# Page attention of a decoder step: the probabilities of the preceding unit are turned after one third of a unit's scores, its values are taken after two thirds

## The chip, the cores and the metric

The kernel runs on one core of a Trainium2 chip. The metric is the device time of one execution in microseconds (us), the median over several runs. The profile is one further execution, recorded by the hardware profiler.

In the rows, PE is TensorE (matrix multiply), PEld its weight loads, DVE is VectorE, ACT is ScalarE, POOL is GpSimd and SP is SyncE, which only issues transfers here.

## What is computed

The program is one layer of a decoder step for a prompt of 1024 tokens and for 8 sample requests. The change touches one stage only: for each request, 8 query heads attend over 8192 cached rows of 288 numbers (256 of the latent, 32 of the rotary part), which lie in pages of 128 rows that a page table names. Cut to that stage, the reference is:

```
def page_step(carry, pages):
    rows = cache[layer, pages]
    logits = jnp.einsum('bqhc,bkc->bqhk', qc, rows).astype(jnp.float32) * MLA_SCALE
    return update(carry, logits, rows[..., :MLA_KV_LORA]), None

def update(carry, logits, vals):
    m, l, acc = carry
    m_new = jnp.maximum(m, jnp.max(logits, axis=-1))
    corr = jnp.exp(m - m_new)
    p = jnp.exp(logits - m_new[..., None])
    l = l * corr + jnp.sum(p, axis=-1)
    acc = acc * corr[..., None] + jnp.einsum('bqhk,bkc->bqhc', p, vals.astype(jnp.float32))
    return (m_new, l, acc)
```

The kernel doesn't carry the maximum along. It takes the maximum, the sum and the weighted rows of every unit (below) for itself and joins them behind the stage.

## The kernel before

The page stage works in 32 units (`NU`), four for each request (`UPB`). A unit is 16 pages' worth of rows, 2.36 MB, spread over 128 partitions. Five engines each run their own program in order and meet at semaphores:

- **POOL** issues one indirect transfer (a gather) per unit, L1185, into one of four row buffers. From unit 4 on it first waits until the values of the unit four before are taken (`valued`), since these read the same buffer.
- **DVE** turns the rows of a unit in three pieces (`turn`, L1294, a stream transpose), k = 0, 1, 2, into `mla_rt`. Each waits until TensorE has used that piece of the unit before. The order on DVE is: pieces 0 and 1 of unit u+1, then the maximum of unit u (`row_max`, L1302, and its negative, L1304), then piece 2 of unit u+1. The maximum waits until all three thirds of the scores of u are made (`used[CG - 1]`).
- **PE** makes the scores of unit u in three thirds (`score`, L1201), turns the probabilities of unit u-1 (`turn_probs`, L1213), and multiplies them with the rows of unit u-1 (`value`, L1224). `turn_probs` waits for the probabilities (`probs`), `value` for their copy out of PSUM (`p_copied`).
- **ACT** copies the turned probabilities (`copy_probs`, L1267), makes the probabilities of unit u once its maximum is there (`exp`, L1259, and the read of its sum), copies the values (`copy_values`, L1272) and lays out the queries of unit u+2 (L1253).
- **SP** stores the record of each unit.

A third of a unit's scores is 24 matmuls in the program and 48 instructions in the trace, a turn of the probabilities 8 in both, the values 16 and 32. The first four units are written out on PE, and then a loop runs over seven requests with four units each; the last unit's turn and values stand behind it. The next stage starts when all engines have ended this one.

Of the kernel before, what the change touches and what calls it, by code (L numbers as in the profile page):

```python
# [64 lines left out]
CG = 3  # L65
# [40 lines left out]
def at_least(eng, s, n):  # L106

    if not isinstance(n, int) or n > 0:
        eng.wait_ge(s, n)
# [560 lines left out]
def stage_mla(nc, ins, outs, top, sem, sb, ps, mats, ones, gq, gkv, latT, lat, obT, part_scr, s_copy, end_phase,  # L670
# [25 lines left out]
    with ExitStack() as st:  # L696
# [35 lines left out]
        with nc.Block() as block, nc.allow_non_contiguous_dma(reason="weights as they lie"):  # L732
            @block.sync
            def _(sp):
                for t in range(QT + 1):
                    sp.wait_ge(row_copied, t + 1)
                    if t < QT:
                        dst = outs["p_mla_rows"][0, 0, t * P:(t + 1) * P, :]
                        src = rst[:, t % 2, :]
                    else:  # L740
                        dst, src = outs["s_mla_rows"][0, :, 0, :], srow[:]
                    sp.dma_start(dst, src).then_inc(row_stored, 16)
                    sp.wait_ge(row_stored, 16 * (t + 1))
# [390 lines left out]
    with ExitStack() as st:  # L1134
# [27 lines left out]
        with nc.Block() as block:  # L1162
# [26 lines left out]
            @block.tensor  # L1189
            def _(pe):  # L1190
                def score(u, s, lo, hi):
                    if lo == 0:
                        pe.wait_ge(q_set, u + 1)
                        at_least(pe, probs, u - 1)
                    for k in range(lo, hi):
                        pe.wait_ge(turned[k], u + 1)
                        pe.sem_inc(pe_at[0], 1)
                        for c in range(k * (CB // CG), (k + 1) * (CB // CG)):
                            for g in range(JG):
                                for i in range(4):  # L1200
                                    last = nc.tensor.matmul(  # L1201
                                        ps[32 * (JG * s + g):32 * (JG * s + g) + 32, i, 0:JN * SQ], q_now[SQ * i:SQ * i + SQ, s, c, :],
                                        rt[SQ * i:SQ * i + SQ, c, JN * g:JN * g + JN, :].rearrange("p n t -> p (n t)"),
                                        start=(c == 0), stop=(c == CB - 1), tile_position=(SQ * i, 32 * (JG * s + g)),
                                        skip_group_check=True)
                        last.then_inc(used[k], 1)

                def turn_probs(u, s):
                    pe.wait_ge(probs, u + 1)
                    at_least(pe, p_copied, u - 1)  # L1210
                    pe.sem_inc(pe_at[1], 1)
                    for n in range(JN):
                        last = nc.tensor.transpose(ps[:, 4 + s, n * JG * 32:(n + 1) * JG * 32],  # L1213
                                                   pr[half[s], n].rearrange("p i t -> p (i t)"),
                                                   mats[half[s], C_ID + JG * 32 * s:C_ID + JG * 32 * (s + 1)])
                    last.then_inc(p_turned, 1)

                def value(u, s, v):
                    pe.wait_ge(p_copied, u + 1)
                    at_least(pe, acced, u - 1)  # L1220
                    for n in range(0, JN, 2):
                        for g in range(4):
                            odd, j = g // JG, g % JG
                            last = nc.tensor.matmul(ps[32 * g:32 * g + 32, 6 + s, 0:KL],  # L1224
                                                    pt[:, s, n + odd, 32 * j:32 * j + 32],
                                                    rows[v][:, JN * j + n + odd, 0:KL], start=(n == 0),
                                                    stop=(n == JN - 2), tile_position=(0, 32 * g),
                                                    skip_group_check=True)
                    last.then_inc(valued, 1)

                def unit(u, v):
                    first = isinstance(u, int) and u == 0
                    score(u, v % 2, 0, CG - 1)
                    if not first:
                        turn_probs(u - 1, (v - 1) % 2)
                    score(u, v % 2, CG - 1, CG)
                    if not first:
                        value(u - 1, (v - 1) % 2, (v - 1) % UPB)

                for v in range(UPB):  # L1240
                    unit(v, v)
                with pe.Fori(1, NB) as b:
                    for v in range(UPB):
                        unit(b * UPB + v, v)
                turn_probs(NU - 1, (NU - 1) % 2)
                value(NU - 1, (NU - 1) % 2, (NU - 1) % UPB)

            @block.scalar
            def _(act):
                def query(u):  # L1250
                    if u >= 2:
                        act.wait_ge(used[CG - 1], u - 1)
                    nc.scalar.activation(q_now[:, u % 2], qq[:, :, u // UPB, :], ACT.Copy).then_inc(q_set, 1)  # L1253

                def exp(u):
                    s = u % 2
                    act.wait_ge(maxed, u + 1)
                    at_least(act, p_turned, u - 1)
                    nc.scalar.activation(pr[half[s]].rearrange("p n i t -> p i n t"),  # L1259
                                         ps[half[s], 0:4, 0:JN * SQ].rearrange("p i (n t) -> p i n t", n=JN), ACT.Exp,  # L1260
                                         bias=negm[half[s], s:s + 1], scale=MLA_SCALE,
                                         accum_out=acc[half[s], u % AS, KL + 1:KL + 2]).then_inc(probs, 1)

                def copy_probs(u):
                    act.wait_ge(p_turned, u + 1)
                    at_least(act, valued, u - 1)
                    nc.scalar.activation(pt[:, u % 2].rearrange("p j n -> p (j n)"), ps[:, 4 + u % 2, :], ACT.Copy  # L1267
                                         ).then_inc(p_copied, 1)

                def copy_values(u):  # L1270
                    act.wait_ge(valued, u + 1)
                    nc.scalar.activation(acc[:, u % AS, 0:KL], ps[:, 6 + u % 2, 0:KL], ACT.Copy).then_inc(acced, 1)  # L1272

                query(0)
                query(1)
                for u in range(NU):
                    if u:
                        copy_probs(u - 1)
                    exp(u)
                    if u:  # L1280
                        copy_values(u - 1)
                    if u + 2 < NU:
                        query(u + 2)
                copy_probs(NU - 1)
                copy_values(NU - 1)
# [1447 lines left out]
```

## Time and profile before

| | |
|---|---|
| median of 3 runs | 2453.87 us (2451.52 to 2464.22) |
| time of the profiled execution | 2459.13 us |
| its span, first to last instruction | 2457.4 us |
| mean granted TensorE clock over the span | 0.919 of full speed |
| page stage, first to last instruction of its loops | about 834 to 1088 us |
| turns of the probabilities in it, first and last | 852.55 and 1082.57 us |

Times inside the program are us from the start of the span. The page stage is about a tenth of the span. [...]

### The profile page before, as it was taken

The page shows a single profiled execution, that of the slowest core. Times are in us where ns is not written, and L with a number is a line of the kernel's source. Part 1 is how long each engine was busy: PE and PEld are TensorE (multiplying, and loading weights), DVE is VectorE, ACT ScalarE, POOL GpSimd, SP SyncE. Part 2 cuts the span into 40 slices and gives each one's busy share as a digit, 9 for nine tenths or more (in the row PEclk, how much of TensorE's full clock was granted, in tenths as well). Part 3 has the DMA queues.
Part 4 walks back from the last instruction along what each step waited for, and adds up shares of the span by engine and source line. Part 5 has one row for each costly group of instructions (what it writes and reads, how often), then busy time and mean ns, then how long its engine had stood idle before and what let it go on. Part 6 is the DMA issues. An engine that isn't in the chain of part 4 may idle for free. (4 is left out here: it accounts for less than half of the span.)

```text
span 2457.4 us, 40037 instructions
## 1 busy us (share of the span) xinstructions
PE 2195.1 (89%) x17388; PEld 1924.9 (78%) x17388; DVE 1065.7 (43%) x1402; ACT 521.5 (21%) x954; POOL 73.2 (3%) x132
## 2 busy tenths in 40 slices
PE   6999968938899889966999998768999999999997
PEld 6999946825577555536889798557999999999997
DVE  4212145564566679952222235456422422422433
ACT  3101014421334223320111123213111111111110
POOL 0000000000410011100000000000000000000000
PEclk8999967658899899987999998968999999999998
DMA  5113141040696379955111111201111111111111
GB/s 189 43 51 120 27 141 55 29 118 3 222 335 218 121 291 354 346 170 182 47 36 47 41 52 69 95 1 43 44 52 43 44 52 44 48 48 44 52 43 78
DMA packets 179011, 247.96 MB, mean 101 GB/s; under 512 B 23219, under 2 KB 164507, under 8 KB 173516
## 3 DMA queue, kind: packets, MB, share of 16 engines
q1 hardware_dynamic: 166992, 162.04, 21.2%
q0 software_dynamic: 5904, 83.95, 9.1%
q8 instruction: 90, 1.47, 0.3%
q10 hardware_dynamic: 5996, 0.25, 0.2%
q14 instruction: 29, 0.24, 0.0%
HBM read 220.35 MB, written 69.87 MB: 118 GB/s over the span
## 5 line engine op out<-in xcount | busy, mean ns | idle before, releaser
L2348 PE MATMUL ps<-xn_hi,mlp_w_hi 128*128 128x344 f32 x768 | 163.7, 322 | 7.7 <-DVE mlp_w_lo L2162 5.3
L2348 PE MATMUL ps<-mlp_xn_lo,mlp_w_hi 128*128 128x344 f32 x768 | 163.3, 321 | 0.0
L2348 PE MATMUL ps<-u_lo,mlp_w_hi 128*128 128x344 f32 x768 | 163.0, 320 | 0.0
L2348 PE MATMUL ps<-u_hi,mlp_w_hi 128*128 128x344 f32 x768 | 162.9, 320 | 0.0
L2348 PE MATMUL ps<-xn_hi,mlp_w_lo 128*128 128x344 f32 x768 | 162.5, 320 | 0.0
L2348 PE MATMUL ps<-u_hi,mlp_w_lo 128*128 128x344 f32 x768 | 162.1, 319 | 0.0
L1201 PE MATMUL ps<-mla_rt,q_now 32*32 32x256 f32 x4608 | 147.6, 389 | 13.6 <-issue 9.0
L2348 PEld LDWEIGHTS ps<-xn_hi,mlp_w_hi 128*128 128x128 f32 x768 | 129.3, 189 | 9.2 <-DVE mlp_w_lo L2162 6.4
L1294 DVE STREAM_TRANSPOSE mla_rt<-mla_rows 128x1536 f32<-128x1536 f32 x72 | 124.5, 1758 | 24.4 <-DMA mla_rows<-in_cache_mla,page_rows 19.9
L1201 PEld LDWEIGHTS ps<-mla_rt,q_now 32*32 32x32 f32 x4608 | 87.0, 107 | 58.8 <-issue 33.0
L2184 DVE TENSOR_TENSOR hT<-hT,ps 128x1032 f32<-128x1032 f32 x28 | 34.4, 1229 | 224.0 <-PE ps L2348 224.0
L2348 PE MATMUL ps<-xn_hi,win_hi 128*128 128x344 f32 x576 | 123.2, 322 | 7.8 <-DVE win_lo L2613 7.8
L2348 PEld LDWEIGHTS ps<-u_lo,mlp_w_hi 128*128 128x128 f32 x768 | 130.0, 189 | 0.0
L2348 PEld LDWEIGHTS ps<-xn_hi,mlp_w_lo 128*128 128x128 f32 x768 | 129.4, 189 | 0.0
L2348 PEld LDWEIGHTS ps<-u_hi,mlp_w_hi 128*128 128x128 f32 x768 | 129.2, 188 | 0.0
L2348 PEld LDWEIGHTS ps<-mlp_xn_lo,mlp_w_hi 128*128 128x128 f32 x768 | 129.1, 189 | 0.0
L2348 PEld LDWEIGHTS ps<-u_hi,mlp_w_lo 128*128 128x128 f32 x768 | 127.9, 188 | 0.0
L2348 PE MATMUL ps<-xn_lo,win_hi 128*128 128x344 f32 x576 | 123.1, 322 | 0.0
L2348 PE MATMUL ps<-xn_hi,win_lo 128*128 128x344 f32 x576 | 122.4, 321 | 0.0
L2136 ACT ACTIVATE mlp_w_hi<-oaT 128x1024 fp32r<-128x1024 f32 x64 | 67.3, 1051 | 237.0 <-PE ps L2348 237.0
L2172 DVE TENSOR_TENSOR obT<-ps,obT 128x1032 f32<-128x1032 f32 x32 | 39.4, 1233 | 175.9 <-PE ps L2348 175.9
L2348 PEld LDWEIGHTS ps<-xn_hi,win_hi 128*128 128x128 f32 x576 | 97.6, 190 | 7.9 <-DVE win_lo L2613 7.9
(381 smaller groups left out, 3746.1 us busy)
## 6 DMA issues: line engine op xcount, KB each, us to landing
out_s_dsa_w<-in_cache_dsa_w SPq DMA_DIRECT2D x8, 4094.0 KB, 80.5
oaT<-in_w_up SPq DMA_DIRECT2D x32, 512.0 KB, 4.1
oaT<-in_w_down SPq DMA_DIRECT2D x32, 512.0 KB, 3.9
obT<-in_w_in SPq DMA_DIRECT2D x23, 512.0 KB, 3.7
gate_w<-in_w_in SPq DMA_DIRECT2D x16, 512.0 KB, 4.0
out_s_dsa_w<-in_cache_dsa_w SPq DMA_DIRECT2D x8, 1022.0 KB, 17.8
s_kv_tile<-in_cache_dsa_w SPq DMA_DIRECT2D x12, 512.0 KB, 5.4
x_scr<-qkvT SPq DMA_DIRECT2D x1, 4128.0 KB, 15.4
```

Of the source, the lines that this page charges most:

```text
L1201: last = nc.tensor.matmul(ps[32 * (JG * s + g):32 * (JG * s + g) + 32, i, 0:JN * SQ], q_now[SQ * i:SQ * i + SQ, s, c, :], rt[SQ * i:SQ * i ...
L1294: nc.vector.transpose(rt[:, k * n:(k + 1) * n], rows[v][:, :, k * n * SQ:(k + 1) * n * SQ].rearrange("p n (c f) -> p c n f", c=n)).then_in ...
L2136: nc.scalar.activation(wh[:, s], raw[:, s], ACT.Copy).then_inc(hi_made[s], 1)
L2172: nc.vector.tensor_tensor(pieces(sq[:, s]), banks(s), pieces(rstd), ALU.mult).then_inc(drained[s], 1)
L2184: nc.vector.tensor_tensor(h, h, banks(s), ALU.add).then_inc(drained[s], 1)
L2348: last = nc.tensor.matmul(out[:, t, 0:TC], w, x[:, k, t * TC:(t + 1) * TC], start=first, stop=stop)
```

## The change

On TensorE the scores of a unit are no longer made in two runs of two thirds and one third, but in three runs of one third each; the turn of the preceding unit stands behind the first, its values behind the second. On ScalarE the copy of the preceding unit's values moves ahead of the probabilities of this unit.

```
                     first = isinstance(u, int) and u == 0
-                    score(u, v % 2, 0, CG - 1)
+                    score(u, v % 2, 0, 1)
                     if not first:
                         turn_probs(u - 1, (v - 1) % 2)
-                    score(u, v % 2, CG - 1, CG)
+                    score(u, v % 2, 1, CG - 1)
                     if not first:
                         value(u - 1, (v - 1) % 2, (v - 1) % UPB)
+                    score(u, v % 2, CG - 1, CG)
...
                     if u:
                         copy_probs(u - 1)
+                        copy_values(u - 1)
                     exp(u)
-                    if u:
-                        copy_values(u - 1)
```

On PE, in the body of the loop over requests, this is the second of its four units, as one piece of the difference. `mla_rt,q_now` are the scores, `mats,smla_pr` the turn of the preceding unit and `first_rows,smla_pt` its values; x24 is one third.

```order
 L1193 REGISTER_ALU
-L1201 MATMUL ps<-mla_rt,q_now 32x256 x48
+L1201 MATMUL ps<-mla_rt,q_now 32x256 x24
 L1213 MATMUL ps<-mats,smla_pr 128x64 x8
 L1201 MATMUL ps<-mla_rt,q_now 32x256 x24
 L1224 MATMUL ps<-first_rows,smla_pt 32x256 x16
+L1201 MATMUL ps<-mla_rt,q_now 32x256 x24
 L1193 REGISTER_ALU
```

A third of the scores has moved from ahead of the turn to behind the values; between turn and values one third still stands, but it is now the second and not the last.

On ACT, before, from the queries of one unit to those of the next (`smla_pt` is the copy of the turned probabilities, `smla_pr` the probabilities, `smla_acc<-ps` alone the copy of the values):

```order
L1253 ACTIVATE q_now<-latT 128x288
L1267 ACTIVATE smla_pt<-ps 128x512
L1259 ACTIVATE smla_pr,smla_acc<-ps,smla_negm 64x4x8x32
L1272 ACTIVATE smla_acc<-ps 128x256
L1253 ACTIVATE q_now<-latT 128x288
```

The same stretch of the change, whose lines are numbered one higher:

```order
L1254 ACTIVATE q_now<-latT 128x288
L1268 ACTIVATE smla_pt<-ps 128x512
L1273 ACTIVATE smla_acc<-ps 128x256
L1260 ACTIVATE smla_pr,smla_acc<-ps,smla_negm 64x4x8x32
L1254 ACTIVATE q_now<-latT 128x288
```

The copy of the values has moved ahead of the probabilities of the next unit. The orders on DVE, POOL and SP are the same in both kernels.

## Rows read from the trace of the kernel before

**Rows 1.** The page of the profile, its first line.

```profile
span 2457.4 us, 40037 instructions
```

**Rows 2.** Busy time by engine in a stretch of the stage, clock, DMA share, GB/s.

```profile
core 0: us, PE busy (x) PEld busy (x) DVE busy (x) ACT busy (x) POOL busy (x), PEclk, DMA share, GB/s
1000.00:1050.00 50.00, 46.99 (x1293) 28.41 (x1280) 45.49 (x36) 17.44 (x35) 6.56 (x7) 1.00 0.96 348
```

**Rows 3.** Timeline, one unit: start, duration, what, idle time before it and releaser.

```profile
957.75 1.93 PE L1224 MATMUL ps<-mla_rows,smla_pt 128*32 128x256 f32 x32
959.47 1.22 DVE L1302 TENSOR_REDUCE smla_acc<-ps 64x1 f32<-64x1024 f32 x1
959.62 2.82 PE L1201 MATMUL ps<-mla_rt,q_now 32*32 32x256 f32 x96
959.99 0.94 POOL L1185 DMA_INDIRECT mla_rows<-in_cache_mla,page_rows  x1 [6.02 <-PE ps L1224]
960.79 1.76 DVE L1294 STREAM_TRANSPOSE mla_rt<-mla_rows 128x1536 f32<-128x1536 f32 x1
960.90 1.11 ACT L1259 ACTIVATE smla_pr<-ps,smla_negm 64x1024 f32<-64x1024 f32 x1 [3.90 <-DVE smla_negm L1304]
961.92 0.19 ACT L1259 ACTIVATION_READ_ACCUMULATOR smla_pr<-ps,smla_negm 64x1 f32 x1
962.37 0.71 PE L1213 MATMUL ps<-mats,smla_pr 64*128 64x64 f32 x8
963.01 1.52 PE L1201 MATMUL ps<-mla_rt,q_now 32*32 32x256 f32 x48
963.11 0.60 ACT L1267 ACTIVATE smla_pt<-ps 128x512 f32<-128x512 f32 x1 [0.41 <-PE ps L1213]
```

**Rows 4.** Who waited for whom from 834 to 1092 us: total, times, longest.

```profile
DVE mla_rt L1294 <- DMA mla_rows<-in_cache_mla,page_rows: 19.9, 16, 6.0
PE ps L1213 <- ACT smla_pr L1259: 9.8, 16, 1.2
DVE mla_rt L1294 <- DMA first_rows<-in_cache_mla,page_rows: 8.6, 5, 3.8
```

**Rows 5.** Timeline of PE, the last two units.

```profile
1077.54 0.68 PE L1213 MATMUL ps<-mats,smla_pr 64*128 64x64 f32 x8 [0.34 <-ACT smla_pr L1259]
1078.15 1.52 PE L1201 MATMUL ps<-mla_rt,q_now 32*32 32x256 f32 x48
1079.61 1.93 PE L1224 MATMUL ps<-mla_rows,smla_pt 128*32 128x256 f32 x32
1082.57 0.68 PE L1213 MATMUL ps<-mats,smla_pr 64*128 64x64 f32 x8 [1.03 <-ACT smla_pr L1259]
1083.94 3.42 PE L1224 MATMUL ps<-mla_rows,smla_pt 128*32 128x256 f32 x32 [0.69 <-ACT smla_pt L1267]
```

**Rows 6.** Timeline, scores of unit 1, first turns, and the turn of unit 7.

```profile
847.63 4.99 PE L1201 MATMUL ps<-mla_rt,q_now 32*32 32x256 f32 x96 [4.36 <-issue]
851.52 0.19 ACT L1259 ACTIVATION_READ_ACCUMULATOR smla_pr<-ps,smla_negm 64x1 f32 x1
852.55 0.71 PE L1213 MATMUL ps<-mats,smla_pr 64*128 64x64 f32 x8
...
913.61 0.71 PE L1213 MATMUL ps<-mats,smla_pr 64*128 64x64 f32 x8
```

**Rows 7.** Timeline, the slowest gather: its issue, and the transpose that waited for it.

```profile
893.04 0.94 POOL L1185 DMA_INDIRECT first_rows<-in_cache_mla,page_rows  x1 [9.70 <-PE ps L1224]
904.78 3.45 DVE L1294 STREAM_TRANSPOSE mla_rt<-first_rows 128x1536 f32<-128x1536 f32 x2 [3.85 <-DMA first_rows<-in_cache_mla,page_rows]
```

**Rows 8.** Timeline of PE, first and last of five pauses inside a run of matmuls.

```profile
866.32 2.35 PE L1201 MATMUL ps<-mla_rt,q_now 32*32 32x256 f32 x69 [1.08 <-issue]
...
903.02 3.39 PE L1201 MATMUL ps<-mla_rt,q_now 32*32 32x256 f32 x52 [2.13 <-issue]
```

**Rows 9.** Busy time by engine in a stretch of 8 us, columns as in rows 2.

```profile
866.00:874.00 8.00, 5.43 (x139) 3.51 (x142) 5.61 (x5) 1.39 (x2) 0.00 (x0) 1.00 0.89 328
```

More of the change, by code:

```diff
@@ L1232, in unit @@
                     first = isinstance(u, int) and u == 0
-                    score(u, v % 2, 0, CG - 1)
+                    score(u, v % 2, 0, 1)
                     if not first:
                         turn_probs(u - 1, (v - 1) % 2)
-                    score(u, v % 2, CG - 1, CG)
+                    score(u, v % 2, 1, CG - 1)
                     if not first:
                         value(u - 1, (v - 1) % 2, (v - 1) % UPB)
+                    score(u, v % 2, CG - 1, CG)
                 for v in range(UPB):
@@ L1278, in _ @@
                         copy_probs(u - 1)
+                        copy_values(u - 1)
                     exp(u)
-                    if u:
-                        copy_values(u - 1)
                     if u + 2 < NU:
```

## Prediction

> **What bounds the kernel now.** I read four views in this order: the busy time of the engines in the stage, the waits, the timeline of one unit, and the last two units. Only the page stage is touched, and the next stage starts when it has ended, so what the stage gains or loses goes into the 2457.4 us of the span undiminished [rows 1].
>
> In a middle stretch three resources are almost full together: in 50 us PE is busy 46.99, DVE 45.49, and the DMA engines 0.96 of the time at 348 GB/s [rows 2]. From the turn of unit 7 at 913.61 [rows 6] to that of unit 30 at 1077.54 [rows 5] there are 23 units in 163.93 us, 7.13 each. What makes it 7.13? PE's own work, if it never waits, is two thirds of scores from 959.62 to the turn at 962.37 (2.75), the turn (0.64), the last third (1.46) and the values (1.87): 6.72 us; the first three are differences of starts in rows 3, the 1.46 is the one from 1078.15 to 1079.61 in rows 5, and the last is the one from 957.75 to 959.62 in rows 3. DVE's is three transposes of 1.76, a maximum of 1.22 and a short negation, about 6.7. The waits name what fills the rest: DVE waited for gathered rows 16 + 5 times, 28.5 us in all, and PE 16 times for probabilities, 9.8 us [rows 4]. The gathers come late because each starts only when the values four units before are taken: POOL issues at 959.99, 0.31 us after the values end at 959.68 [rows 3]. So the loop before runs over four units: values, gather, transposes, scores, values. The chain through the probabilities is shorter, and this is the number to take along. Between the last two turns there is nothing on PE but that chain. It runs from 1077.54 to 1082.57, 5.03 us: the turn and the last third of scores take 0.61 + 1.52 and end at 1079.67, then DVE's maximum, its negation and the exponential take 2.90 until the next turn starts [rows 5]. The values of the unit before (1079.61 to 1081.54) lie beside this, and in the middle of the stage so do the first two thirds of the next unit. 5.03 is well below 7.13, and the chain has room.
>
> **The change, part by part.** It adds and removes no matmul, no transfer and no activation. It moves one third of the scores behind the values on PE, and a copy on ACT.
>
> *On PE.* The maximum of unit u needs all three thirds of its scores. Before, the last third stood directly behind the turn of u-1. Now the sequence from one turn to the next is: turn of u-1, second third of u, values of u-1, last third of u, maximum and exponential, turn of u. Everything in it is serial: PE takes its list in order, and the turn waits for the exponential. The chain grows by the second third and by the values, which lay beside it before: 5.03 + 1.46 [rows 5] + 1.87 [rows 3] = 8.36 us per unit. That is above 7.13 and above PE's 6.72, so the chain becomes the bound. Behind the last third PE has only the first third of u+1 to do, about 1.4 us (half of 2.75), and then stands idle for some 1.5 us in each unit.
>
> *On ACT.* The copy of the turned probabilities (0.60) starts 0.10 us after the turn ends, in the second third of scores (1.46), and stays hidden. The copy of the values, now ahead of the exponential, runs in the last third of the scores and the maximum, and costs nothing; left behind the exponential it would cost nothing either, since PE needs it only two units later. The queries of u+2 fall between exponential and copy, 0.4 us in the 0.7 us of the turn.
>
> *On the gathers.* Counted from the turn, the values end where they did: one third stands between them in both kernels. So a gather is issued 4.3 us after the turn as before (959.99 is 4.31 after the turn ahead of it, which started at 957.75 less 1.46 and 0.61, 955.68). The slowest gather landed 11.74 us after its issue [rows 7], that is 16.0 after its turn. DVE wants the rows after two turns at 8.36 and some 0.4, at 17.1. The waits for rows, 28.5 us in total, should therefore nearly vanish, but they are not won: they become idle time of DVE ahead of the maximum, since the chain is longer than they were. This is where the stall goes.
>
> *The ends.* The first turn doesn't wait for the second third any more. The exponential of unit 0 is done at 851.71 [rows 6] and the turn starts about 0.1 later, 851.8 instead of 852.55: 0.7 us won once. Behind the last turn nothing changes.
>
> *The sum.* Before, 31 distances between turns took 1082.57 - 852.55 = 230.0 us. After, 31 x 8.36 = 259.2 us from 851.8, so the last turn starts at 1111.0 and not at 1082.57: +28.4 us. On top come two terms that rows bound but don't fix. In the first seven units PE pauses five times inside a run of matmuls, 1.08 to 2.25 us long and 8.4 us together [rows 8]. Such a pause costs nothing if it falls in the first third of scores, where there are now 1.5 us of slack, and all of it elsewhere. And TensorE is slow in the first units: two thirds took 4.99 us there instead of 2.82 [rows 3, 6], and a pause of 1.6 us ahead of the first turn may keep it so a little longer. Together these are 0 at the least and 8.4 at the most; of PE's work only a fifth is the covered third, but with fewer gathers in flight the pauses may shrink. I take 3. That makes +31 us: 2459.1 + 31 = 2490 against the profiled execution's own 2459.13, and 2485 against the median of 2453.87, which lies 5.3 below it.
>
> **The rivals.**
>
> *The gathers give more than the chain takes (faster).* If only the time at which a buffer comes free counted, the move would bring the values 1.46 us earlier against their own unit's scores, and a loop over four units would be shorter by 0.36 each, down to PE's 6.72 at best: 23 x 0.36 = 8 us and some in the first units, 2444. For it speaks that DVE waited 21 times for rows [rows 4]. It decides only if the new chain is below 7.13 us, so 1.2 us of the 8.36 would have to lie beside each other. I find no pair that can: the values and the last third are on one engine. If the overlap is less, between 7.13 and 7.5, the result would be within 0.5%, which is what a measurement of this kernel can tell from no change.
>
> *The clock drops on top (slower still).* TensorE would be idle about 1.5 us in every 8.4. Before, 2.13 us of pause were followed by 52 matmuls in 3.39 us, where 48 usually take 1.52, and after two short idle times the last values took 3.42 instead of 1.93 [rows 5, 8]. [...]
>
> *The change does nothing.* That can't quite be excluded: if the waits of before hide a longer chain elsewhere, the stage stays at 7.13 to 7.5.
>
> **How the numbers follow.** Chances: the chain at about 8.4 us, 0.82; the clock rival 0.10; nothing within 0.5%, 0.05; faster 0.03. The likeliest case's own range is 28.4 less 2 (0.06 us per unit of error in the chain) to 28.4 + 8.4: +26 to +37, 2480 to 2491. The runs of before spread from 2451.5 to 2464.2, and part of the clock rival (two or three units at the low level) lies above, so for 8 in 10 I widen it to 2474 to 2502. Slower by over 0.5% is 0.82 + 0.10, faster 0.03, same 0.05.
>
> **What would show it.** The distance between turns in the middle should be 8.3 to 8.5 us, with PE idle about 1.5 us ahead of each turn and released by the exponential. DVE should wait for PE ahead of each maximum, about 1.5 us, instead of for transfers; POOL's issue should stay 4.3 us behind the turn, and the DMA rate should fall from 348 to about 300 GB/s (348 x 7.13 / 8.36). A distance near 7.1 with waits for rows would make me wrong, and so would a granted clock below 1.00 in the middle of the stage. With many idle times of PE inside groups, the 3 us for the first units is mis-sized.

## The result and the profile after

The changed kernel takes 2535.9 us (median of 4 runs, 2534.3 to 2542.9) against 2454.8 us (the kernel before, now the median of 4 runs): 1.033 times as long, with a 95% interval of 1.030 to 1.036. The direction was forecast, the size was not: 81 us were lost where 31 were expected, and the time lies outside the range.

The first line of the page, which answers to [rows 1], and one stretch of 50 us, which answers to [rows 2]:

```profile
span 2534.8 us, 40037 instructions
```

```profile
core 0: us, PE busy (x) PEld busy (x) DVE busy (x) ACT busy (x) POOL busy (x), PEclk, DMA share, GB/s
1000.00:1050.00 50.00, 41.44 (x894) 22.77 (x894) 31.12 (x25) 12.81 (x25) 4.69 (x5) 0.84 0.67 230
```

No resource is near full any more: PE is busy 41 of 50 us, DVE 31, and the transfers have fallen from 348 to 230 GB/s, below the 300 that a chain of 8.4 us would give. The granted clock, 1.00 before, is 0.84.

The waits of the stage, from 834 to 1172 us, answer to [rows 4]:

```profile
DVE smla_acc L1302 <- PE ps L1201: 87.0, 31, 6.9
PE ps L1213 <- ACT smla_pr L1260: 53.5, 32, 2.9
DVE mla_rt L1294 <- DMA mla_rows<-in_cache_mla,page_rows: 6.5, 1, 6.5
```

DVE waits for rows once, at the start, and not 21 times. Instead its maximum waits for the scores in 31 of 32 units, and PE waits for the probabilities at every turn. This is the longer chain, as forecast. Rows picked from one unit and a half of it, in the order of time (to be held beside [rows 3]; PEld are the weight loads):

```profile
987.16 0.68 PE L1213 MATMUL ps<-mats,smla_pr 64*128 64x64 f32 x8 [1.57 <-ACT smla_pr L1260]
987.77 1.52 PE L1201 MATMUL ps<-mla_rt,q_now 32*32 32x256 f32 x48
989.22 1.93 PE L1224 MATMUL ps<-mla_rows,smla_pt 128*32 128x256 f32 x32
991.08 1.05 PEld L1201 LDWEIGHTS ps<-mla_rt,q_now 32*32 32x32 f32 x46 [0.41 <-issue]
991.09 3.26 PE L1201 MATMUL ps<-mla_rt,q_now 32*32 32x256 f32 x96
991.46 0.94 POOL L1185 DMA_INDIRECT mla_rows<-in_cache_mla,page_rows  x1 [7.82 <-PE ps L1224]
992.70 1.16 PEld L1201 LDWEIGHTS ps<-mla_rt,q_now 32*32 32x32 f32 x50 [0.56 <-issue]
993.36 1.23 DVE L1302 TENSOR_REDUCE smla_acc<-ps 64x1 f32<-64x1024 f32 x1 [2.18 <-PE ps L1201]
994.80 1.11 ACT L1260 ACTIVATE smla_pr<-ps,smla_negm 64x1024 f32<-64x1024 f32 x1 [3.20 <-DVE smla_negm L1304]
996.24 0.68 PE L1213 MATMUL ps<-mats,smla_pr 64*128 64x64 f32 x8 [1.90 <-ACT smla_pr L1260]
...
998.58 3.29 PE L1224 MATMUL ps<-mla_rows,smla_pt 128*32 128x256 f32 x32
1001.80 3.25 PE L1201 MATMUL ps<-mla_rt,q_now 32*32 32x256 f32 x96
1006.62 0.68 PE L1213 MATMUL ps<-mats,smla_pr 64*128 64x64 f32 x8 [1.57 <-ACT smla_pr L1260]
```

The first distance between turns is 9.08 us and the second 10.38. Up to 991.09 the first is the forecast to 0.01 us: turn, second third, values. But then the maximum is released 2.27 us after the start of the last third (993.36 - 991.09), though the matmuls of a third take only 1.52 [rows 5] and the kernel before released its last maximum 1.63 us after the start of such a third at 1078.15:

```profile
1079.78 1.23 DVE L1302 TENSOR_REDUCE smla_acc<-ps 64x1 f32<-64x1024 f32 x1 [1.94 <-PE ps L1201]
```

The matmul record runs through, but the weight loads show a pause of 0.56 us inside the third, up to 992.70; it begins 0.7 us after POOL started to issue a gather at 991.46. In the second distance, the values take 3.29 instead of 1.93. The clock in stretches of 1 us shows why:

```profile
997.00:998.00 1.00, 1.00 (x45) 0.66 (x38) 1.00 (x1) 0.56 (x1) 0.00 (x0) 0.99 0.99 424
998.00:999.00 1.00, 1.00 (x20) 0.20 (x8) 0.52 (x2) 0.00 (x0) 0.00 (x0) 0.50 0.99 424
999.00:1000.00 1.00, 1.00 (x16) 0.53 (x12) 1.00 (x1) 0.00 (x0) 0.00 (x0) 0.50 1.03 442
1000.00:1001.00 1.00, 1.00 (x16) 0.46 (x12) 0.49 (x1) 0.00 (x0) 0.00 (x0) 0.50 0.01 0
...
1002.00:1003.00 1.00, 1.00 (x47) 0.64 (x32) 0.00 (x0) 0.34 (x1) 0.81 (x1) 1.00 0.00 0
```

The columns are those of the 50 us row; the last but two is the granted clock. Behind the idle time of 1.90 us that ends at 996.24 it was at 0.50 of full speed from 998 to 1001 us, and was back at 1.00 from 1002. Of the 31 distances between turns, 4 are 9.0 to 9.1 us and 27 are 10.0 to 10.9; in these 27 the clock was at 0.50 for part of the distance, in the 4 it was not.

The main measure below is the mean distance between the starts of L1213's runs, from the turn of unit 7 to that of unit 30 (23 distances). It is worked out from the timeline of PE of each kernel. Whole times carry more scatter: where the stage begins differs by up to 20 us between the profiled executions, for reasons ahead of it. The last column is the sum of all 31 distances. Each ratio is against the kernel before in the same comparison, whose median was 2454.5 to 2458.8 us in the later ones.

| kernel | median, us | ratio to before, interval | mean distance | first to last turn |
|---|---|---|---|---|
| before | 2454.8 | | 7.13 | 230.0 |
| the change | 2535.9 | 1.033 (1.030 to 1.036) | 10.20 | 317.3 |
| change on TensorE only | 2529.0 | 1.031 (1.026 to 1.035) | 9.64 | 300.7 |
| change on ScalarE only | 2464.5 | 1.003 (1.001 to 1.006) | 7.25 | 237.6 |
| filler behind the first third | 2512.0 | 1.024 (1.020 to 1.028) | 8.94 | 279.6 |
| filler between the units | 2514.2 | 1.023 (1.018 to 1.028) | 9.00 | 280.5 |
| filler and DVE busy | 2510.7 | 1.021 (1.016 to 1.026) | 8.94 | 280.3 |
| filler and late gather | 2493.1 | 1.014 (1.011 to 1.017) | 8.37 | 263.8 |
| late gather alone | 2523.1 | 1.028 (1.022 to 1.033) | 9.63 | 302.1 |
| turn moved only | 2468.1 | 1.003 (1.001 to 1.006) | 7.43 | 241.5 |
| values moved only | 2485.4 | 1.012 (1.009 to 1.016) | 8.09 | 263.2 |
| before, once more | 2455.6, one run | | 7.24 | 234.5 |

### The profile page after: what moved, and what is told of

It reads as the page before. It is cut to its first block and busy times, and to the rows that moved or that the text cites. A ratio compares the mean times of both kernels' runs of the same rounds, so it can differ in the third digit from the quotient of the medians.

```text
span 2534.8 us, 40037 instructions
## 1 busy us (share of the span) xinstructions
PE 2228.8 (88%) x17388; PEld 1930.9 (76%) x17388; DVE 1066.6 (42%) x1402; ACT 522.6 (21%) x954; POOL 73.1 (3%) x132
## 5 line engine op out<-in xcount | busy, mean ns | idle before, releaser
L1201 PE MATMUL ps<-mla_rt,q_now 32*32 32x256 f32 x4608 | 174.5, 429 | 13.8 <-issue 5.9
L1201 PEld LDWEIGHTS ps<-mla_rt,q_now 32*32 32x32 f32 x4608 | 96.6, 113 | 65.7 <-issue 50.0
```

What stands on the lines that cost most here:

```text
L1201: last = nc.tensor.matmul(ps[32 * (JG * s + g):32 * (JG * s + g) + 32, i, 0:JN * SQ], q_now[SQ * i:SQ * i + SQ, s, c, :], rt[SQ * i:SQ * i ...
```

## The experiments

**The two halves of the change.** The first kernel has the new order on TensorE and the old one on ScalarE, the second the reverse.

```
                 for u in range(NU):
                     if u:
                         copy_probs(u - 1)
-                        copy_values(u - 1)
                     exp(u)
+                    if u:
+                        copy_values(u - 1)
```

> TensorE's new order (turn after one third, values after two), ScalarE's old order (the exponential ahead of the copy of the preceding unit's values). If the new order on TensorE makes all of the loss, the time is that of the change, about 2536, with 10.2 to 10.4 us between turns. Rival: the copy of the values, 0.38 us, now ahead of the exponential, holds it back; then at least 0.4 us per unit comes off, 31 x 0.4 = 12 us, 2524 or less.

> TensorE's old order, ScalarE's new one. Here the values end after the last third (1.9 us behind it), and the copy of them now stands ahead of the exponential, whose maximum is ready 1.4 us behind the last third: the exponential comes some 0.9 us later, and the chain goes from 5.0 to 5.9 us, still below 7.13. Chain theory: no change beyond 5 us, 2455 to 2460. Rival, that ScalarE's order matters by itself: 0.9 us in each unit in which TensorE waits for the exponential, up to 31 x 0.9 = 28 us, 2483.

With TensorE's order alone the time is 2529.0 us and with ScalarE's alone 2464.5. So TensorE's order makes nearly all of the loss. ScalarE's alone is 10.0 us above the kernel before, more than the 5 that were expected; where these lie is not shown, since its distance of 7.25 us is that of the kernel before when profiled once more (below). Under the new order of TensorE the medians are 7 us apart, less than the 12 that the rival wanted, and the copy doesn't hold the exponential back: in the last units, which have no gather to issue, the two distances at full clock are 8.34 and 8.35 us with ScalarE's old order, and with the new one they are 8.33 to 8.39 in the kernels with a filler (below). What differs in the two traces is how often the clock fell, in 16 of 31 distances here and in 27 in the change. Why it fell less often here is not shown, and one trace of each can't tell whether ScalarE's order has a part in it.

**A filler against the clock.** To the changed kernel, three matmuls on constants are added in each unit (`mats` against itself, 256 columns each), behind the first third of scores and ahead of the turn, where TensorE waits 1.57 us for the exponential in most units. They wait for nothing and write where the next turn will write.

```
+                def fill(n, cols, s):
+                    for _ in range(n):
+                        nc.tensor.matmul(ps[:, 4 + s, 0:cols], mats[:, C_ID:C_ID + P], mats[:, 0:cols],
+                                         start=True, stop=True, skip_group_check=True)
...
                     score(u, v % 2, 0, 1)
+                    fill(3, 256, (v - 1) % 2)
                     if not first:
                         turn_probs(u - 1, (v - 1) % 2)
```

> [...] If the granted clock falls because of that idle time, it stays at 1.00, the distance of turns falls from 10.4 to the 9.1 that units at full clock showed, and the time by 31 x 1.2 = 37 us, to about 2500. If the clock isn't what costs (only the longer chain), the time stays at 2536, or rises to 2550 where the filler gets in the way.

A stretch of 50 us, and one unit on PE:

```profile
950.00:1000.00 50.00, 47.76 (x1058) 30.08 (x1059) 37.03 (x29) 15.05 (x29) 4.70 (x5) 1.00 0.81 278
```

```profile
989.65 0.68 PE L1213 MATMUL ps<-mats,smla_pr 64*128 64x64 f32 x8 [0.39 <-ACT smla_pr L1266]
990.26 1.52 PE L1201 MATMUL ps<-mla_rt,q_now 32*32 32x256 f32 x48
991.71 1.93 PE L1224 MATMUL ps<-mla_rows,smla_pt 128*32 128x256 f32 x32
993.58 3.29 PE L1201 MATMUL ps<-mla_rt,q_now 32*32 32x256 f32 x96
996.80 1.56 PE L1233 MATMUL ps<-mats 128*128 128x256 f32 x6
998.46 0.68 PE L1213 MATMUL ps<-mats,smla_pr 64*128 64x64 f32 x8
```

The clock stays at 1.00 in all 31 distances, the mean distance falls from 10.20 to 8.94 us, and the kernel with more work is 24 us faster than the change. That is less than the 37 expected, but the sum of the distances fell by 37.7 (317.3 to 279.6). Of the rest, 9 us are the start of the stage, which came later in this profiled execution (first turn at 852.16 us, in the change at 842.98). So the loss of clock is caused by the idle time, and costs 1.26 us in each unit on average. What is left is 8.94, not 8.36.

**The last third.** Why does it take 2.25 us? It directly precedes the first third of the next unit, and it directly follows the values. The same filler was put between it and the next third.

```
                     score(u, v % 2, CG - 1, CG)
+                    fill(3, 256, v % 2)
```

> The same three matmuls, but between the last third of a unit's scores and the first third of the next. In units at full clock the maximum was released 2.25 us after the start of the last third, in the kernel before 1.60, and the record of the next third starts at 1.64. If the next third, which runs directly behind it in other columns of the array, slows the last one, then the filler (which takes all rows and columns) keeps them apart: release at 1.6, distance of turns 8.4, full clock, 31 x 0.65 = 20 us below the other filler, 2480. Rival, that the last third is slow because it follows the values: no difference between the two fillers, 2500.

There is no difference between the two fillers (9.00 and 8.94 us), so the neighbour doesn't slow it. But this trace shows the third by itself. Here is one from the middle of the stage, and one near its end, where POOL has no gather left to issue:

```profile
1104.18 2.29 PE L1201 MATMUL ps<-mla_rt,q_now 32*32 32x256 f32 x48
1104.56 0.94 POOL L1185 DMA_INDIRECT mla_rows<-in_cache_mla,page_rows  x1 [7.97 <-PE ps L1224]
1106.51 1.22 DVE L1308 TENSOR_REDUCE smla_acc<-ps 64x1 f32<-64x1024 f32 x1 [2.24 <-PE ps L1201]
...
1113.31 1.52 PE L1201 MATMUL ps<-mla_rt,q_now 32*32 32x256 f32 x48
1114.94 1.23 DVE L1308 TENSOR_REDUCE smla_acc<-ps 64x1 f32<-64x1024 f32 x1 [1.54 <-PE ps L1201]
```

Both follow the values, so that isn't it either. With a gather issued 0.38 us into it the third takes 2.29, without one 1.52. These rows alone can't say whether it is the issue, or something else that had ended by then. The last three distances between turns in this kernel are 8.39, 8.34 and 8.37 us: the forecast chain.

**The gather issued later.** To the kernel with the filler behind the first third, POOL gets one wait more. The same wait was then tried without the filler.

```
                     if u >= UPB:
                         pool.wait_ge(valued, u - (UPB - 1))
+                        pool.wait_ge(used[CG - 1], u - (UPB - 1) + 1)
```

> The kernel with the filler behind the first third, and POOL issues each gather only when the last third of the unit in hand is done, 2 us later than before. Theory: the issue of a gather, which falls in the last third of scores, is what stretches this from 1.61 to 2.0 to 2.3 us; the last three units, which have no gather to issue, were at 1.61 and at 8.35 us between turns. Then the last third is at 1.61 throughout, turns are 8.4 us apart (the issue falls beside the first third and the filler, which have slack), and the time falls by 28 x 0.6 = 17 us, to 2495. Rival: something else in the last units (the transfers that have ended, not the issue): no change, 9.0 us and 2512. If the gathers come too late now, DVE waits for rows again and the distance grows.

> The changed kernel with each gather issued behind the last third, and without the filler. The two costs behind the longer chain should add: with the filler the late issue took 19 us (2512 to 2493), so here 2536 less 17 to 19, about 2518, with the last third at 1.61 us, 8.4 us between turns in units at full clock and 9.6 to 9.8 in the others, and a granted clock of 0.83 to 0.9. Rival: the late issue cures the clock as well, or the clock fell only since the stretched third made the idle time longer: then 2493 with a clock of 1.00.

With the filler, on PE, POOL and DVE:

```profile
991.36 2.66 PE L1202 MATMUL ps<-mla_rt,q_now 32*32 32x256 f32 x96
993.00 1.23 DVE L1309 TENSOR_REDUCE smla_acc<-ps 64x1 f32<-64x1024 f32 x1 [1.54 <-PE ps L1202]
993.74 0.94 POOL L1186 DMA_INDIRECT first_rows<-in_cache_mla,page_rows  x1 [7.40 <-PE ps L1202]
```

The maximum is released 1.64 us after the start of the third, the mean distance is 8.37 us, and the time is 2493.1, 19 us less (17 expected). The issue of the gather, or what starts with it, stretches the third beside which it falls. The expectation gave slack as the reason why it costs nothing at its new place, and that isn't what the trace shows. The issue at 993.74 falls at the end of the first third and on the filler, and the weight loads of both run without a pause, the filler's from 993.95:

```profile
993.95 1.16 PEld L1234 LDWEIGHTS ps<-mats 128*128 128x128 f32 x6 [0.41 <-issue]
```

TensorE waits about 0.27 us ahead of the turn, less than a pause of 0.56 would need, and most distances are 8.34 us, as in the last units, which issue no gather. Why these matmuls are not held up is open.

Without the filler the issue falls where TensorE has ended the first third and is idle. The last third is short as well, but the clock is not cured:

```profile
950.00:1000.00 50.00, 39.66 (x921) 22.45 (x921) 34.32 (x28) 14.12 (x28) 5.30 (x6) 0.86 0.69 254
```

The mean distance is 9.63 us and the time 2523.1. The clock still falls in 24 of 31 distances, so the stretched third is not what brings it down. Distances at full clock are 8.33 to 8.35 us as expected, the others mostly 9.9 to 10.1 where 9.6 to 9.8 was expected. On the means the two costs add: 10.20 - 9.63 = 0.57 by the late gather alone, 10.20 - 8.94 = 1.26 by the filler alone, and both together 10.20 - 8.37 = 1.83, their sum. That the sum comes out to the hundredth is luck, since single distances don't add so well: from unit 7 to unit 28 the late gather takes 0.74 us off a distance at full clock (9.08 to 8.34) and 0.42 off one with a fallen clock (10.42 to 10.00), and it has two slow distances fewer.

**DVE kept busy.** To the kernel with the filler one transpose between spare tiles is added on DVE in each unit, in its idle time.

```
                             turn(u + 1, k)
+                        if u:
+                            nc.vector.transpose(spare[:, 1], spare[:, 0])
                     row_max(u)
```

> The kernel with the filler behind the first third, and one transpose more of 1.4 us on DVE in each unit, between spare tiles, behind the first two transposes and so in the idle time ahead of the maximum. In the kernel before, gathers were issued beside a third of scores that stayed at 1.61 us, and DVE was busy then; here it is idle. If DVE's idleness matters, the last third goes to 1.6 us and the time to about 2495. If not, the last third stays at 2.0 to 2.3, and the time is 2512 or a little more, since the spare transpose ends near the point at which the maximum is wanted.

```profile
988.06 3.29 PE L1203 MATMUL ps<-mla_rt,q_now 32*32 32x256 f32 x96
988.07 1.40 DVE L1326 STREAM_TRANSPOSE spare<-spare 128x1216 f32<-128x1216 f32 x1
988.43 0.94 POOL L1187 DMA_INDIRECT mla_rows<-in_cache_mla,page_rows  x1 [7.98 <-PE ps L1226]
990.34 1.22 DVE L1310 TENSOR_REDUCE smla_acc<-ps 64x1 f32<-64x1024 f32 x1 [0.87 <-PE ps L1203]
```

DVE works beside the issue, and the maximum is still released 2.28 us after the third's start. The distance is 8.94 us as without it. DVE's idleness doesn't matter.

**Each move alone.** First only the turn, then only the values (with ScalarE's new order), both as differences against the kernel before.

```
-                    score(u, v % 2, 0, CG - 1)
+                    score(u, v % 2, 0, 1)
                     if not first:
                         turn_probs(u - 1, (v - 1) % 2)
-                    score(u, v % 2, CG - 1, CG)
+                    score(u, v % 2, 1, CG)
                     if not first:
                         value(u - 1, (v - 1) % 2, (v - 1) % UPB)
```

> Only the turn moves (one third, turn, two thirds, values; ScalarE as before). The chain is turn, two thirds, maximum, exponential: 5.03 + 1.46 = 6.5 us, below the 7.13 of the kernel before; TensorE's own work is 6.7. Chain theory: within 10 us of before, 2450 to 2465, distance of turns 7.0 to 7.4, clock 1.00. Rival, that any third taken out of the shade of the maximum and exponential costs its 1.46 us in each unit: 31 x 1.46 = 45 us, 2500.

```
                     score(u, v % 2, 0, CG - 1)
                     if not first:
                         turn_probs(u - 1, (v - 1) % 2)
-                    score(u, v % 2, CG - 1, CG)
-                    if not first:
                         value(u - 1, (v - 1) % 2, (v - 1) % UPB)
+                    score(u, v % 2, CG - 1, CG)
```

> Only the values move (two thirds, turn, values, last third; the copy of the values ahead of the exponential). The values wait 1.37 us from the start of the turn for the copy of the probabilities, then the chain is 1.37 + 1.87 + 1.6 + 2.8 = 7.6 us, and 8.1 to 8.3 with the slow last third at each issue of a gather. TensorE is idle for 0.7 us at the copy and little else, so the clock stays at 1.00. Chain theory: 31 x (8.2 - 7.42) = 24 us, 2479, which is slower than before, but by less than a third of the change. Rival, that the values ahead of the last third bring the whole loss: 2530.

The turn alone costs 0.3% (2468.1 against 2458.3 in the same comparison, 9.9 us), at the edge of what was expected and far from the rival's 45: a chain of 6.5 us stays below the others. The values alone cost 27 us (2485.4 against 2458.3), where 24 was expected. They give 8.09 us with a gather at the last third and 7.66 in the last three units without one, where 8.1 to 8.3 and 7.6 were expected. PE waits 0.69 us for the copy of the probabilities and 0.28 for the exponential:

```profile
987.36 0.68 PE L1213 MATMUL ps<-mats,smla_pr 64*128 64x64 f32 x8 [0.28 <-ACT smla_pr L1258]
988.73 1.93 PE L1224 MATMUL ps<-mla_rows,smla_pt 128*32 128x256 f32 x32 [0.69 <-ACT smla_pt L1266]
```

That is less idle time than the change has, in two pieces, and the clock stayed at 1.00 in the middle of the stage. So the full loss needs both moves: each alone makes 10 and 27 us of it, and only together do they leave TensorE idle for some 1.6 us in every unit and bring its clock down to 0.50 in most of them (27 of 31).

**The kernel before once more.** In its trace no third was stretched, though gathers are issued in the first third of each unit there.

> The kernel before, profiled once more on this chip. In its first trace the third beside which a gather is issued took 1.61 us, in all variants 2.0 to 2.3. If that is a property of its order, it is 1.61 again and turns are 7.13 apart; if it was one of that execution or chip, it is 2.0 to 2.3 here, and turns are 7.2 to 7.4 apart as with either move alone.

```profile
992.71 3.31 PE L1201 MATMUL ps<-mla_rt,q_now 32*32 32x256 f32 x96
996.08 0.68 PE L1213 MATMUL ps<-mats,smla_pr 64*128 64x64 f32 x8
```

Two thirds take 3.31 us here where [rows 3] has 2.82, and the distance is 7.24 against 7.13. So the same kernel shows the stretch in one trace and not in another. It isn't a matter of the order, and the first trace happened to be without it; whether that goes with the execution or with the chip is not shown.

This trace also says what bounds the kernel before when the stretch is there. PE's own work is then 6.72 + 0.49 = 7.21 us (3.31 for two thirds instead of 2.82), most distances are 7.2, and PE waits for the probabilities twice in the whole stage, 1.5 us, where the first trace has 16 times and 9.8 us. DVE waits for rows here too, 22 times and 29.1 us, but PE's list is the longer.

## Why the prediction was wrong

**The bound before: right in that the chain had room, not shown in the rest.** Moving the turn alone, which lengthens the chain to 6.5 us, cost 0.3%. That the loop over the gathers makes the 7.13 was read from the waits of one trace, and no run freed a buffer earlier or later to test it. In the second trace of the same kernel it is PE's own work with the stretch, 7.2 us, that sets most distances. The two lie close together, and which is the longer differs from trace to trace.

**The chain of 8.36 us: right.** With the clock and the gather's issue taken out of the way it measures 8.37. The sum of the 31 distances is then 263.8 us, where the working had 259.2 and 3 for the first units. The idle time ahead of the turn is about 1.6 us where 1.5 was forecast. The waits for rows vanished, and their time became idle time of DVE ahead of the maximum, as forecast. Of the loss of 3.07 us per distance (10.20 - 7.13) the chain is 1.24; against the second trace of the kernel before, with 7.24, it is 1.13 of 2.96.

**The step that failed is the term that took every piece of PE's work at its full-clock length, with the falling clock kept as a rival at 0.10.** It fell in 27 of 31, where the range left room for two or three. An estimate from the rows of before puts its price in a unit at 3.7 us: two thirds of scores at 4.99 us instead of 2.82 [rows 3, 6], and the values at 3.42 instead of 1.93 [rows 5], both slow ones at a granted clock of 0.50 for most of their time (848 to 852 and 1085 to 1087 us). Measured it was smaller, 1.26 on average over all units and 1.3 in a unit with a fallen clock (10.42 less 9.08), because it was low for about 3.4 us of such a unit, in the second third and the values. What spoke against the rival was one stretch of 8 us in which PE was busy only 5.43 us, at clock 1.00 [rows 9]. That showed that a single idle time can pass unpunished. It said nothing about an idle time that returns in every unit, and the pause ahead of 903.02 [rows 8], of 2.13 us, already had the granted clock at 0.50 behind it:

```profile
904.00:906.00 2.00, 2.00 (x42) 1.31 (x26) 1.22 (x1) 0.00 (x0) 0.00 (x0) 0.50 1.03 438
```

In the changed kernel the granted clock averages 0.84 over 50 us. The filler, which fills the idle time and holds it at 1.00, shows the cause.

**The second term that was mis-sized is the last third of scores.** The chain took 1.52 us of matmuls from the last two units [rows 5], and these have no gather to issue. In the middle of the stage it costs 0.57 us more in each unit on average. Nothing in the first trace of the kernel before showed it: two thirds with a gather's issue beside them took 2.82 us, and one more execution of the same kernel shows 3.31.

On the means of the middle, chain 1.24, clock 1.26 and gather's issue 0.57 make the whole 3.07 us. Over 31 distances that would be 95 us; the sum of distances grew by 87 (230.0 to 317.3), since the first units were slow before too, and the median by 81.

**The rivals.** The faster one was wrong as argued: not a single gather was waited for in the middle, and it didn't help. The copy on ScalarE, costed at nothing, adds nothing to the chain of 8.36 us; alone in the order of before it made the kernel 10 us slower, for a reason that the runs don't show.

None of the kernels tried is faster than the kernel before.

## What to carry to other kernels

When engines hand work around in a ring, write down everything that lies between one hand-over and the next on the engine that works in order. A piece moved from the covered side to the other added its full length here: one third of scores and the values, 3.3 us, lengthened a chain of 5.03 us, which had 2.1 of slack, to 8.34 to 8.37 where neither the clock nor a gather's issue held it up, and so made it the bound. Where the sum says that TensorE will idle in every turn of a loop, price the lower clock in every turn (it came in 27 of 31 here), and don't take a single idle time without loss of clock as evidence against it. Take the length of a step from several places of the trace, and ask what ran beside it there: the last units had the cleanest chain, but no gathers.

## What the runs showed of the hardware

In the changed kernel TensorE was idle 1.4 to 1.9 us ahead of each turn but the last (2.90), and its granted clock fell from 1.00 to 0.50 in 27 of 31 distances, mostly for 3.4 us, though not in the other 4, with idle times of 1.6 to 1.9 us at their ends. With about 0.3 us of idle time in each unit (the filler), or 0.69 and 0.28 us in two pieces (values moved only), it stayed at 1.00 in the middle of the stage. Three matmuls without use in each unit made the kernel 24 us faster (2535.9 to 2512.0).

When POOL issues an indirect gather of 2.36 MB (0.94 us), the 48 matmuls of a third beside it take 2.0 to 2.3 us until their semaphore fires, instead of 1.6. The records of the matmuls don't always show that: in the changed kernel the record of the last third and the next runs on as one block of 3.26 us. The release of the next engine does (2.27 us after the start), and so do the weight loads, with a pause of 0.56 us. An idle DVE is not the cause (2.28 us with DVE busy), nor the preceding values (1.64 us behind them with the gather issued later), nor the following scores (2.29 us with the filler ahead of them). The stretch is there in 9 of the 10 traces in which the issue fell beside a third of scores. Issued on the filler's matmuls of 128x128 the gather held nothing up that the trace shows: their weight loads take 1.16 us without a pause. Whether POOL's 0.94 us of issuing does it or the transfers that start with it stays open, and so does why one of the two traces of the kernel before is free of it.
